# Five weight blocks' lower parts made by VectorE instead of GpSimd in a float32 decoder step

### Which function is being tuned?

```python
x = x + rms_norm(mixer(rms_norm(x, g0)), g1)      # mixer 0: conv_module, mixer 1: nsa
f = squared_relu_mlp(rms_norm(x, g2))             # relu(h @ w1)**2 @ w2, inner width 4096
x = x + rms_norm(f, g3)
x = x + sigmoid(x @ w_ple_gate + b) * (p @ w_ple)

# conv_module
u = h @ w_pw1 + b_pw1
u = u[:, :1024] * sigmoid(u[:, 1024:])
y = silu(layer_norm(depthwise_conv(u, 31 taps)))
return y @ w_pw2 + b_pw2
```

### What was edited?

VectorE makes the lower parts of five blocks: 0 (in two halves) and 1, both of pw1, and the second block of pw2, of q and of gate1. GpSimd only waits until such a block is there and goes on. VectorE's points are: block 0's first half between its reciprocal and the wait for the spread factor, its second half ahead of the third chunk of the first norm; block 1 after that norm; pw2's block after the third scaled chunk and ahead of the first lower part; q's ahead of the seventh chunk's scaling; gate1's between the reciprocal and the wait for the factor. ScalarE's upper part of gate1's second block moves ahead of the root of the norm before gate1.

```diff
+SPLIT_ON_DVE = (1, W_OF["pw2"] + 1, W_OF["q"] + 1, W_OF["gate1"] + 1)
...
             def split_weights(first, last):
                 for j in range(first, last):
                     k = PLACE[B_OF["w", j]][1]
+                    if j in SPLIT_ON_DVE:
+                        pool.wait_ge(w_ready, j + 1)
+                        continue
                     pool.wait_ge(w_hi_ready, j + 1)
...
-            pool.wait_ge(w0_hi_ready, 1)
-            nc.gpsimd.tensor_tensor(w_lo[0][:, 0:WB // 2], w_raw[:, 0, 0:WB // 2], w_hi[0][:, 0:WB // 2].bitcast(F32),
-                                    ALU.subtract).then_inc(w0_ready, 1)
-            pool.wait_ge(w_hi_ready, 1)
-            nc.gpsimd.tensor_tensor(w_lo[0][:, WB // 2:], w_raw[:, 0, WB // 2:], w_hi[0][:, WB // 2:].bitcast(F32),
-                                    ALU.subtract).then_inc(w_ready, 1)
...
+                if layer == 1:
+                    split_weight(W_OF["gate1"] + 1)
                 std(norm)
...
                 out_of(0)
-                if layer == 1:
-                    split_weight(W_OF["gate1"] + 1)
                 out_of(1)
...
-            def get_rstd(n):
+            def split_low(j):
+
+                k = PLACE[B_OF["w", j]][1]
+                dve.wait_ge(w_ready, j)
+                dve.wait_ge(w_hi_ready, j + 1)
+                nc.vector.tensor_tensor(w_lo[j % 2][:, :], w_raw[:, k, :], w_hi[j % 2][:, :].bitcast(F32),
+                                        ALU.subtract).then_inc(w_ready, 1)
+
+            def first_half():
+
+                dve.wait_ge(w0_hi_ready, 1)
+                nc.vector.tensor_tensor(w_lo[0][:, 0:WB // 2], w_raw[:, 0, 0:WB // 2], w_hi[0][:, 0:WB // 2].bitcast(F32),
+                                        ALU.subtract).then_inc(w0_ready, 1)
+
+            def second_half():
+
+                dve.wait_ge(w_hi_ready, 1)
+                nc.vector.tensor_tensor(w_lo[0][:, WB // 2:], w_raw[:, 0, WB // 2:], w_hi[0][:, WB // 2:].bitcast(F32),
+                                        ALU.subtract).then_inc(w_ready, 1)
+
+            def get_rstd(n, beside=None):
                 dve.wait_ge(std_ready, n + 1)
                 nc.vector.reciprocal(rstd_q[:, :], rstd_q[:, :]).then_inc(rstd_ready, 1)
+                if beside is not None:
+                    beside()
                 dve.wait_ge(rstd_out, n + 1)
...
-            def pre_norm(n, g, name):
-
-                get_rstd(n)
+            def pre_norm(n, g, name, beside=None, at=None, then=None):
+
+                get_rstd(n, beside)
                 for m in range(C + 1):
+                    if m == at:
+                        then()
                     if m < C:
...
-            pre_norm(0, 0, "conv")
+            pre_norm(0, 0, "conv", first_half, 2, second_half)
+            split_low(1)
...
                 if m == 2:
+                    split_low(W_OF["pw2"] + 1)
                     dve.wait_ge(cmp_mm, NOW)
...
-            pre_norm(5, 4, "nsa")
+            pre_norm(5, 4, "nsa", at=6, then=lambda: split_low(W_OF["q"] + 1))
...
-            post_norm(8, 7, "x1")
+            post_norm(8, 7, "x1", lambda: split_low(W_OF["gate1"] + 1))
```

More of the change, by code:

```diff
@@ L1742, in mlp, with post_norm @@
                 add_square(norm, C - 1)
-            def post_norm(n, g, name):
-                get_rstd(n)
+            def post_norm(n, g, name, beside=None):
+                get_rstd(n, beside)
                 done = []
```

### Where does the old version spend its time?

How to read it: one execution, slowest core, us unless ns; L and a number is a source line. 1 busy time by engine, 2 the same in 40 slices (tenths; PEclk the granted TensorE clock), 3 DMA queues, 4 the chain that set the end, 5 groups by cost and what they waited for, 6 DMA issues and landing times.

```text
span 1754.9 us, 31115 instructions
## 1 busy us (share of the span) xinstructions
PE 1692.4 (96%) x13335; PEld 1575.2 (90%) x13335; DVE 773.1 (44%) x1103; ACT 625.0 (36%) x974; POOL 603.8 (34%) x287
## 2 busy tenths in 40 slices
PE   6999999999999999999999888999999999999989
PEld 6998879899999999998999545668899999999988
DVE  5999971620312122365064757884340111312263
ACT  4211153532413223244222446875443231413232
POOL 4551323233343433232333003665324343333422
PEclk9998999999999999999999998999999999999999
DMA  8229704133332222141336871002212222222211
GB/s 257 85 91 162 242 25 165 73 121 122 119 111 84 75 84 84 49 176 65 86 116 194 285 266 50 2 1 86 97 49 73 82 87 97 72 96 74 74 71 55
DMA packets 63915, 184.27 MB, mean 105 GB/s; under 512 B 23186, under 2 KB 24738, under 8 KB 49890
## 3 DMA queue, kind: packets, MB, share of 16 engines
q1 hardware_dynamic: 63106, 181.37, 31.5%
q10 hardware_dynamic: 128, 0.88, 0.3%
q0 software_dynamic: 544, 0.03, 0.0%
HBM read 171.22 MB, written 16.45 MB: 107 GB/s over the span
## 4 chain that ended last, share of the span: by engine, by line
PE 85%; DVE 5%; ACT 4%; DMA 2%; SPq 2%; issue 1%; POOL 1%; ACTq 0%; DVEq 0%
PE ps L738 23%; PE ps L740 22%; PE ps L739 22%; PE ps L917 6%; PE ps L1201 2%; PE ps L1191 2%; PE ps L1218 2%; DVE x L1757 1%; DVE hb L1694 1%; POOL w_lo L656 1%; PE ps L1037 1%; DVE hb L1765 1%; SPq L554 1%; ACT w_hi L1263 1%; ACT ha L1310 1%
## 5 line engine op out<-in xcount | busy, mean ns | idle before, releaser
L656 POOL TENSOR_TENSOR w_lo<-w_raw,w_hi 128x2048 fp32r<-128x2048 f32 x97 | 448.7, 4626 | 835.5 <-ACT w_hi L1263 835.5
L738 PE MATMUL ps<-ha,w_hi 128*128 128x288 f32 x1920 | 571.8, 298 | 18.9 <-DVE hb L1694 15.0
L739 PE MATMUL ps<-hb,w_hi 128*128 128x288 f32 x1920 | 568.6, 296 | 0.0
L740 PE MATMUL ps<-ha,w_lo 128*128 128x288 f32 x1920 | 568.4, 296 | 0.0
L738 PEld LDWEIGHTS ps<-ha,w_hi 128*128 128x128 f32 x1920 | 362.8, 189 | 27.6 <-issue 16.2
L740 PEld LDWEIGHTS ps<-ha,w_lo 128*128 128x128 f32 x1920 | 363.1, 189 | 0.0
L739 PEld LDWEIGHTS ps<-hb,w_hi 128*128 128x128 f32 x1920 | 362.8, 189 | 0.0
L738 PE MATMUL ps<-hid_hi,w_hi 128*128 128x288 f32 x1024 | 302.1, 295 | 0.0
L740 PE MATMUL ps<-hid_hi,w_lo 128*128 128x288 f32 x1024 | 301.9, 295 | 0.0
L739 PE MATMUL ps<-hid_lo,w_hi 128*128 128x288 f32 x1024 | 301.9, 295 | 0.0
L1263 ACT ACTIVATE w_hi<-w_raw 128x2048 fp32r<-128x2048 f32 x97 | 185.0, 1907 | 166.1 <-PE ps L740 164.8
(11 more groups left out here) (262 smaller groups left out, 2022.6 us busy)
## 6 DMA issues: line engine op xcount, KB each, us to landing
w_raw<-in_w SPq DMA_DIRECT2D x97, 1024.0 KB, 4.8
ring<-in_sel_pages SPq DMA_DIRECT2D x64, 256.0 KB, 3.9
ring<-in_cmp_pages SPq DMA_DIRECT2D x40, 256.0 KB, 4.2
attn_t<-in_win SPq DMA_DIRECT2D x16, 512.0 KB, 6.6
cmp_hb<-in_cmp_pages SPq DMA_DIRECT2D x16, 256.0 KB, 3.9
big<-in_cmp_pages SPq DMA_DIRECT2D x16, 256.0 KB, 3.8
x<-in_x SPq DMA_DIRECT2D x4, 576.0 KB, 5.6
w_late<-in_w SPq DMA_DIRECT2D x2, 1024.0 KB, 6.3
```

Of the source, the lines that this page charges most:

```text
L656: nc.gpsimd.tensor_tensor(w_lo[j % 2][:, :], w_raw[:, k, :], w_hi[j % 2][:, :].bitcast(F32), ALU.subtract).then_inc(w_ready, 1)
L738: nc.tensor.matmul(to, wh, chunk(hi, k, a * HT, HT), start=k == 0, stop=False)
L739: nc.tensor.matmul(to, wh, chunk(lo, k, a * HT, HT), start=False, stop=False)
L740: return nc.tensor.matmul(to, wl, chunk(hi, k, a * HT, HT), start=False, stop=k == C - 1)
```

### How long did it take before?

| | |
|---|---|
| median of 3 runs | 1760.38 us (1752.55 to 1763.82) |
| the profiled execution's time | 1756.69 us |
| its span | 1754.9 us |
| granted TensorE clock, mean | 0.988 |
| TensorE matmul busy | 1692.4 us, 96% |
| VectorE busy | 773.1 us, 44% |
| ScalarE busy | 625.0 us, 36% |
| GpSimd busy | 603.8 us, 34% |
| GpSimd's whole-block weight subtracts, L656 | x97 in the page's row, 448.7 us, 4626 ns each |
| TensorE waiting for VectorE's lower parts, L1694 | 15.0 us in 5 waits, longest 4.8 us |
| TensorE and its weight load waiting for GpSimd's weights, L656 | 1.0 us and 4.6 us |

### Did it help?

| | before | after |
|---|---|---|
| median of 22 runs each | 1759.3 us (1752.55 to 1763.82) | 1750.87 us (1744.74 to 1754.79) |
| span of the profiled execution | 1754.9 us | 1747.2 us |
| TensorE matmul busy | 1692.4 us | 1690.2 us |
| whole-block weight subtracts of GpSimd | 97, 448.7 us | 93, 430.5 us |

A forecast was written before the change was run, and what follows sets the result against it. TensorE, 96% busy, was taken as the bound, with gains only where it idles behind VectorE. Start -2.2, pw2 +0.2, q -1.7 and last gate -1.6 sum to -5.3 us, perhaps half a microsecond more: 1755 us, range 1748 to 1761.

The forecast's parts named there:

- The mechanism: At four points TensorE idles behind VectorE subtracts from SBUF that end only after GpSimd's; only there can the change win.
- VectorE's price: VectorE's own weight subtracts at the four points: estimated 2.4 us for 2048 columns and 1.3 us for 1024.
- q: q stage: 2.7 us of stall go, VectorE's 2.4 us ahead of chunk seven cost +1.0 us; -1.7 us in all.
- pw2: pw2 stage: VectorE's 2.4 us stand ahead of a subtract that lost only 1.0 us; +0.2 us.
- The start: Start of the kernel: first staged chunk no longer waits for GpSimd, and a mostly hidden stall goes; -2.2 us.
- a stall at chunk six: At the start: a VectorE subtract stretched to 4.68 us, most of it hidden, gives 0.4 us back.
- Gate1: Last gate stage: stall removed, less the subtract's overhang and a delayed root; -1.6 us in all.
- The 3.5 us of stall: At the last gate: stall of VectorE's operation beside GpSimd's subtract, 3.5 us, claimed to go.
- the later root: At the last gate: ScalarE's earlier copy delays the root, costing 0.4 us.
- half a microsecond: Whole kernel: perhaps half a microsecond more gained from a shorter dip of the granted clock.

### Why was the prediction right?

The main cause of the 8.4 us: a GpSimd subtract held VectorE's SBUF work, which TensorE's first matmuls of a stage wait for, and the change takes GpSimd's subtract out of these points. A kernel with all of the change, in which GpSimd does unused subtracts at the start, q and gate1 again, took 1758.89 us beside 1759.86 us for the kernel before: the gain was gone. In its trace 1.8 us came back at q and 3.9 us at gate1, as much as the change had won there; at the start it held other operations than the kernel before, so the size of that part rests on the comparison of the traces. Some 1.4 us at gate1 and 0.9 us at the start are not waiting but a faster pace of TensorE's matmuls.

- **The mechanism**, that TensorE can only win where it idles behind VectorE's stretched operations, held. Those that took between 1.79 and 4.68 us took 0.75 or 0.76 us, and TensorE's waits for the activations' lower parts fell from 15.0 to 8.9 us.
- **VectorE's price**, put at 2.4 us for 2048 columns and 1.3 us for 1024 from the 0.75 us for 576 columns, was 2.23 to 2.28 and 1.22 us. The Trainium skill (GPSIMD Engine Reference, "3.1 Elementwise — side-by-side cycle accounting") gives for a float32 add of 2048 columns 2293 ns on VectorE and 4497 ns on GpSimd; the 2.28 and 4.5 to 4.6 us of the traces agree.
- **q**, forecast at -2.7 us of stall, +1.0 us given back, -1.7 us in all, measured -2.7, +1.1 and -1.6 us; with that part alone the first tile came 1.6 us earlier too. In two of the five traces in which q was unchanged the first tile came 1.5 us later still, at a granted clock of 0.71.
- **pw2**, forecast at +0.2 us, measured +0.1 us to TensorE's first matmul, and pw2's part alone took 1758.99 us beside 1758.65 us. VectorE's own block ahead of the lower part ate what the end of the hold gave, as forecast.
- **The start** was mis-sized: -2.2 us forecast, -3.1 us measured in the trace, and 3.2 us, with an interval that holds zero, for the start's part alone. The forecast summed an earlier first matmul (1.75 us) and a stall at chunk six of which only 0.4 us lay in sight. The first matmul came 1.6 us earlier (5.69 instead of 7.29 us after the root), and the wait of 0.39 us at chunk six went. The two are one path: in two executions where the first matmul came 1.7 and 2.0 us earlier by itself and chunk six stayed stretched, TensorE waited 3.13 and 2.46 us there, and the third tile came 1.2 us later and 0.5 us earlier. It is the end of chunk six's stretch that lets the earlier start count. Most of the rest, for which the sum had no term, is the pace: TensorE began 24 matmuls in 5.9 us from its first one before it went over to 42 in 6.0 us, and in the changed kernel 16 in 3.9 us, then 45 in 5.8 us. Eight matmuls fewer at 0.24 instead of 0.13 us are 0.9 us, an estimate from these rows. The granted clock reads 1.00 in all four stretches, but in another execution the same pace at the start (11 matmuls in 2.7 us) stands under 0.50, so the slow pace is likely the half clock; these rows do not show it.
- **Gate1** was the step most mis-sized: -1.6 us forecast, -3.9 us measured, and 4.2 us by the medians with that part alone. The 3.5 us of stall were right. The subtract was forecast to outlast TensorE's spreading of the factor by 1.5 us; it did by 0.7 us (root to the first scaling: 2.82 us before, 3.51 us after), and the later root cost 0.26 and not 0.4 us: -2.6 us of wait. VectorE's subtract is hardly needed for these: with ScalarE's earlier copy alone GpSimd's subtract began 2.6 us earlier after the root and held VectorE's add for 1.90 instead of 4.27 us, which saved 2.4 us of the wait, and that kernel took 1756.27 us beside 1755.62 us with VectorE's subtract too, a difference within the noise. The other 1.4 us are the stretch of half clock (mean granted clock 0.75 before, 1.00 after, over the stage's first 6.1 us), for which the whole forecast allowed half a microsecond.

The forecast total, -5.3 us and perhaps half a microsecond more, was thus some 3 us short, all of it at the start and at gate1. The Trainium skill (TensorE: Matmul & The Clock Gate, Part 1) has the array at 1.2 GHz after idle time and at 2.4 GHz once busy; the traces agree on the two levels, with a granted clock of 0.50 over 2.7 us at the start of one trace and of 1.00 in most stretches. That it was the shorter wait that saved gate1 the half clock is not shown. Two traces with 2.19 us of idle time ahead of gate1 were without it, and the five with about 4.75 us and the one with 2.40 us had it. But at q the same 2.51 us of idle time went before a clock of 1.00 in three traces and of 0.71 in two, and at chunk six of the start the clock fell after 2.35 and 3.13 us and not after 2.46 us. The length of the wait alone does not decide it, and how often an execution of either kernel pays the 1.4 us is open.

### What carries over to other kernels?

Where a VectorE operation with two SBUF operands ends just after a GpSimd operation, it was held, not slow: compare its length with the same form elsewhere. Then move GpSimd's work off that moment (at gate1 an earlier copy on ScalarE, and with it an earlier subtract, gave nearly all of the wait that was saved), or let VectorE do it if its own time fits into a wait it has anyway (the spread of a factor at gate1) or late in its order (q). Directly ahead of the operation that TensorE waits for (pw2) the trade gives nothing, and an earlier start counts only once the next hold-up behind it is gone as well.

### What did the runs show of the hardware?

- Who is held differs from execution to execution: with the start of the kernel before unchanged, VectorE's first lower part began 0.15 to 0.63 us after GpSimd's second half in three traces and lasted 2.33 to 2.82 us. In two others it began 0.04 and 0.45 us ahead of it and lasted 0.76 and 1.10 us (the 1.10 behind GpSimd's first half), and GpSimd's second took 2.96 and 2.88 instead of 2.35 us.
- The same idle time of TensorE does not always go before the same clock: after 2.51 us at q the granted clock over the next 5.8 us was 1.00 in three traces, with 43 or 44 matmuls begun, and 0.71 in two, with 32, and q's first tile came 19.8 and 21.3 us after the root.
- Stages that no run changed vary by as much as the parts of the gain. From q's first tile through the attention to the next norm's root it took 435.2 to 439.0 us over the eight traces, and from pw1's third tile to the layer norm's root 203.7 us in four, 206.9 us in three and 202.1 us in one. The start's part alone had a span of 1759.9 us in its profile, above that of the kernel before, and was still 2.5 us shorter at the start. Single spans do not tell a change of 3 us; stretches between fixed rows do.
- A GpSimd subtract of 128x2048 took 3.60 us with a float32 output and one source used twice, 4.37 us with a float32r output and the same sources, and 4.52 us with two different ones.
